# A hybrid decoder step on one core: wide attention pairs in two scored pieces, query tiles in rising order, causal mask written into the forget bias

## The chip, the cores and the metric

One core of a Trainium2 chip. The metric is the device time of one execution in microseconds (us); the kernel before ran in 2418.18 us, the median of 3 runs (2414.43 to 2420.55). Everything is float32.

## What is computed

One inference step of a hybrid decoder layer for a prompt of 1024 tokens and for 8 requests of 8 new tokens each. Only the attention of the prompt matters here. Each block of 128 queries ("query tile", 0 to 7) runs four branches over eight heads of 64 columns: compressed (CMP), selected (SLC) and windowed (WIN) attention of the NSA mixer, and forgetting attention (FOX). With 16 blocks in all, SLC keeps every block and is causal attention over all keys.

```
lc = einsum(q, kc) * scale + tb[bucket(dc)];   pc = masked_softmax(lc, dc >= 0)
ls = einsum(q, kg) * scale + tb[bucket(ds)];   softmax over all keys up to the query
lw = einsum(q, kw) * scale + tb[bucket(dw)];   mask (dw >= 0) & (dw < WINDOW)     # WINDOW 512
o_nsa = g0 * (pc @ vc) + g1 * (ps @ vs) + g2 * (pw @ vw)
l  = einsum(q, k) * scale + cq - ck;           # cumulated log-forget of the query and of the key
o_fox = masked_softmax(l, kpos <= qpos) @ v
```

A row's own `cq` does not change its softmax, so the kernel adds only the key's part, `neg_sums`, and the causal mask.

## The kernel before, in words

The kernel is one program of several stages. The stage in question, `prompt_attention` (L675), goes through 128 pairs (`PAIRS`, L655): two turns (halves of the heads), in each the eight query tiles in `TILE_ORDER` 6, 0, 5, 1, 4, 2, 3, 7, in each tile eight pairs in the fixed `ORDER`: CMP 0, SLC 0, SLC 1, WIN 0, CMP 1, WIN 1, FOX 0, FOX 1. A pair is two heads ("halves", one on each half of TensorE's rows). Its width is its number of keys: 128 (i + 1) for SLC and FOX of tile i, at most 640 for WIN, 8 i + 7 for CMP. A pair over 512 columns is wide (`p.wide`).

A pair goes through five steps on four engines, and each engine's own order is written out by hand:

- TensorE computes the scores (`scores`, L770, matmul at L787) three pairs ahead (`AHEAD`). PSUM has four banks for them, two for each half. A narrow pair takes one bank of each half in turn with its neighbour; a wide pair takes both (512 columns and the rest), so it waits until the logits of the pair before are done, and the pair behind it waits for its own.
- VectorE adds the bias and takes the negated maximum in one custom instruction per half (`logits`, L907). FOX takes two per half: the columns before the diagonal block (L894), then the diagonal block with its own bias tile `diag_fox` (L897), which starts from the first one's minimum.
- ScalarE takes the exponential and its sum (`exps`, L952); VectorE the reciprocal (`invert`, L916); GpSimd multiplies each half by it and by the gate (L1017, semaphore `normed`, one count a half).
- TensorE turns (transposes) the pair's 128-column blocks into PSUM (`turn`, L804), up to four blocks in a chunk; it waits for both halves. ScalarE (L961) and VectorE (L924) copy the chunk to SBUF.
- TensorE multiplies by the values (`weighted_values`, L835 for NSA, L826 for FOX) one and two pairs behind the second pair of a branch; ScalarE copies the outputs (L968, L970).

TensorE's order for pair p is: turn of the first chunk, scores of p + 3, turn of the second chunk, values. VectorE's: copy of the first chunk, logits of p + 3, reciprocal of p + 2, copy of the second chunk.

`diag_fox` (two buffers) is made by GpSimd (`set_diagonal`, L999): the forget bias's diagonal block plus the causal mask, once a tile ahead of WIN 0. SyncE loads the biases: at the start those of turn 0, and at the end of turn 0, each once its last reader is through, those of turn 1. Behind them its queue holds the gate rows, the page numbers, eight copies of `neg_past`, constants, `neg_rows` (L759), and only then the loads for the next stage.

## Time and profile before

| | |
|---|---|
| median of 3 runs | 2418.18 us (2414.43 to 2420.55) |
| profiled execution | 2415.19 us, its span 2413.4 us |
| granted TensorE clock over the span | 0.994 |
| TensorE busy | 2315.4 us, 96% of the span |
| VectorE, ScalarE, GpSimd busy | 1210.4, 551.5, 830.9 us |
| the stage of the change | 341.5 to 729.5 us of the span |

In the profile, PE is TensorE's matmuls, PEld its weight loads, DVE VectorE, ACT ScalarE, POOL GpSimd, SP SyncE. A float32 matmul stands as two passes, so two matmuls of the code are four of the trace. In the views of lines and timelines a row reads: line, engine, operation, output <- input, shapes, count, then busy time and mean, and in brackets the engine's idle time before it with what ended it.

### The profile page before, as it was taken

What the parts mean: (1) busy time and instruction counts of PE and PEld (TensorE: products, weight loads), DVE (VectorE), ACT (ScalarE), POOL (GpSimd) and SP (SyncE); (2) the same over time, 40 slices, a digit from 0 to 9 for tenths busy, and PEclk for the clock granted to TensorE, in tenths of its full rate; (3) what the DMA queues carried; (4) which work ended last, traced back from release to release, by engine and by line L of the source; (5) the groups of instructions that cost most, each with busy time, mean ns of one, the idle gap of its engine ahead of it and who ended that gap; (6) DMA issues with size and microseconds to landing.
All of it is one profiled execution on the core that took longest, in us unless ns stands there. A gap on an engine that the chain in (4) does not pass through costs nothing.

```text
span 2413.4 us, 32493 instructions
## 1 busy us (share of the span) xinstructions
PE 2315.4 (96%) x11863; PEld 1504.4 (62%) x11863; DVE 1210.4 (50%) x3019; ACT 551.5 (23%) x1328; POOL 830.9 (34%) x874
## 2 busy tenths in 40 slices
PE   9999997888888999999999999999999999999999
PEld 4544664545546777688886468888888874443343
DVE  4876626666662444523323784333334325229765
ACT  0001016666662333111111221111011010001131
POOL 0000004544553000565662444333333337203531
PEclk9999999999999999999999999999999999999999
DMA  5423820021038886632225101111111116444201
GB/s 186 107 80 85 279 97 37 2 93 49 2 98 220 243 233 176 202 88 86 72 88 161 66 31 53 36 54 36 36 53 36 36 62 207 160 143 146 75 18 57
DMA packets 185960, 240.37 MB, mean 100 GB/s; under 512 B 53435, under 2 KB 128833, under 8 KB 184265
## 3 DMA queue, kind: packets, MB, share of 16 engines
q1 hardware_dynamic: 181018, 218.99, 29.6%
q0 software_dynamic: 3616, 9.73, 1.2%
q10 hardware_dynamic: 1168, 9.58, 1.2%
q8 instruction: 95, 1.56, 0.3%
q14 instruction: 63, 0.52, 0.1%
HBM read 216.18 MB, written 37.99 MB: 105 GB/s over the span
## 4 chain that ended last, share of the span: by engine, by line
PE 56%; DVE 2%; ACT 1%; issue 0%; DVEq 0%; ACTq 0%
PE ps L2227 36%; PE ps L2391 11%; PE ps L2280 5%; PE ps L2448 2%; PE ps L2378 1%; DVE xT L153 1%; PE ps L2456 1%; ACT xT L2501 0%; PE ps L2284 0%; DVE arena L2979 0%; ACT arena L2598 0%; DVE stats L2653 0%; PE ps L2323 0%; DVE xT L1382 0%; DVE queries L2982 0%
## 5 line engine op out<-in xcount | busy, mean ns | idle before, releaser
L2227 PE MATMUL ps<-xT,arena 128*128 128x272 f32 x1920 | 472.7, 393 | 1.8 <-DVE arena L1384 1.8
L2227 PEld LDWEIGHTS ps<-xT,arena 128*128 128x128 f32 x1920 | 363.9, 190 | 77.5 <-DVE arena L1384 2.3
L2227 PE MATMUL ps<-queries,arena 128*128 128x272 f32 x1312 | 331.6, 393 | 1.8 <-DVE queries L2794 1.0
L2227 PEld LDWEIGHTS ps<-queries,arena 128*128 128x128 f32 x1312 | 249.0, 190 | 54.0 <-DVE queries L2794 1.4
L236 PE MATMUL ps<-arena,xT 128*128 128x512 f32 (+1 forms) x512 | 199.2, 552 | 0.8 <-issue 0.8
L952 ACT ACTIVATE arena<-arena 128x640 f32<-128x640 f32 (+15 forms) x256 | 164.3, 642 | 70.6 <-DVE arena L907 41.0
L1017 POOL TENSOR_SCALAR arena<-arena,gates 128x55 f32<-128x55 f32 (+15 forms) x192 | 122.8, 649 | 160.3 <-DVE arena L916 160.1
L236 PEld LDWEIGHTS ps<-arena,xT 128*128 128x128 f32 x512 | 98.2, 192 | 101.4 <-issue 94.5
L787 PE MATMUL ps<-arena,queries 64*128 64x512 f32 (+11 forms) x704 | 126.5, 460 | 26.2 <-DVE arena L907 16.4
L2227 PE MATMUL ps<-arena 128*128 128x272 f32 x576 | 147.8, 393 | 0.0
L2391 PE MATMUL ps<-arena 128*128 128x512 f32 x312 | 140.6, 599 | 0.0
L2391 PE MATMUL ps<-xT,arena 128*128 128x512 f32 x304 | 131.7, 592 | 0.0
L804 PE MATMUL ps<-ident,arena 64*128 64x64 f32 (+4 forms) x1760 | 92.4, 233 | 37.6 <-POOL arena L1017 24.9
L804 PEld LDWEIGHTS ps<-ident,arena 64*128 64x128 f32 (+4 forms) x1760 | 70.9, 140 | 90.4 <-POOL arena L1017 50.6
L2227 PEld LDWEIGHTS ps<-arena 128*128 128x128 f32 x576 | 109.3, 190 | 22.9 <-issue 0.5
L153 DVE STREAM_TRANSPOSE xT<-arena 32x256 f32<-32x256 f32 x264 | 115.0, 436 | 8.5 <-DMA arena<-in_x_all 4.5
L907 DVE CUSTOM_DVE_ANT_0 arena<-ps,arena 128x55 f32<-128x55 f32 (+15 forms) x192 | 96.1, 538 | 39.9 <-PE ps L787 39.6
L924 DVE COPY xT<-ps 128x512 f32<-128x512 f32 (+11 forms) x176 | 82.9, 480 | 59.3 <-PE ps L804 58.9
L3114 POOL TENSOR_TENSOR arena<-arena 128x1088 f32<-128x1088 f32 x22 | 54.2, 2485 | 163.1 <-DVE arena L2809 159.0
L2280 PE MATMUL ps<-arena 128*128 128x512 f32 x256 | 110.3, 592 | 0.0
L2391 PEld LDWEIGHTS ps<-arena 128*128 128x128 f32 x312 | 57.5, 190 | 81.2 <-issue 78.5
L458 PE MATMUL ps<-xT,queries 128*128 128x363 f32 (+1 forms) x336 | 106.5, 478 | 0.0
(345 smaller groups left out, 3250.2 us busy)
## 6 DMA issues: line engine op xcount, KB each, us to landing
arena<-in_cache_fox_kv SPq DMA_DIRECT2D x72, 256.0 KB, 4.7
arena<-in_w_ffn_down SPq DMA_DIRECT2D x68, 256.0 KB, 3.6
arena<-in_w_in SPq DMA_DIRECT2D x16, 1024.0 KB, 5.3
xT<-in_w_ffn_down SPq DMA_DIRECT2D x64, 256.0 KB, 3.7
xT<-in_cache_fox_kv SPq DMA_DIRECT2D x56, 256.0 KB, 6.1
arena<-in_cache_nsa_kv SPq DMA_DIRECT2D x64, 192.0 KB, 8.0
arena<-in_w_ffn_up SPq DMA_DIRECT2D x11, 1024.0 KB, 5.4
arena<-in_w_ffn_gate SPq DMA_DIRECT2D x11, 1024.0 KB
```

The lines of the kernel that those rows point to most:

```text
L153: ins = nc.vector.transpose(out[q * 32:(q + 1) * 32, :, z * 32:(z + 1) * 32], rows[z * 32:(z + 1) * 32, :].rearrange("p (c w) -> p c w", c ...
L236: mm = pe.matmul(ps[:, bank_of(i, n), 0:b - a], keep.xT[:, c, t0:t0 + m], w_rows[:, c, a:b], start=(c == 0), stop=(c == KD - 1))
L458: mm = pe.matmul(ps[:, first + b, 0:n], query_place(keep, kind, g)[:, c, :], keep.xT[:, c, t0:t0 + n], start=(c == 0), stop=(c == KD - 1))
L787: mm = pe.matmul(scores_at(p, half, s, w), q, keys, start=True, stop=True)
L804: mm = pe.transpose(ps[0:w, turn_bank(p, c, r), (2 * x + half) * HD:(2 * x + half + 1) * HD], probs_of(p, half, s, w)[rows], keep.ident[ro ...
L907: nc.vector.tensor_tensor_reduce(dst, scores_at(p, half), bias, -1.0, FLOOR, ALU.add, ALU.min, low).then_inc(logits_done, 1)
L924: nc.vector.tensor_copy(turned_of(p)[0:w, t0:t0 + m, :, p.j, HD:P], ps[0:w, turn_bank(p, c, 1), 0:m * P].rearrange("p (t h q) -> p t h q", ...
L952: nc.scalar.activation(x, x, ACT.Exp, bias=nmax[:, p.n % 4, half, 0:1], scale=-1.0, accum_out=sums[:, p.n % 4, half:half + 1]).then_inc(ex ...
L1017: nc.gpsimd.tensor_scalar(x, x, sums[:, p.n % 4, half:half + 1], gate, ALU.mult, ALU.mult).then_inc(normed, 1)
L2227: mm = pe.matmul(ps[:, first + BANK_OF[z], 0:PIECE], weight[:, j, :], moving[:, j, :], start=(j == 0 and z in (1, 6, 5, 7)), stop=(j == kk ...
L2280: mm = pe.matmul(ps[:, q + n, :], mergedT[:, c, t0:t0 + m], at.w_out[:, c, cols], start=(c == 0), stop=(c == KD - 1))
L2391: mm = pe.matmul(ps[:, (0 if z in (1, 2, 7, 4) else 4) + i, :], left[:, i * P:(i + 1) * P], moving, start=(j == 0 and z in (1, 6, 5, 7)), ...
```

## The change

The scores of a wide pair are made in two equal pieces. Each piece has one bank for each half and takes the two banks in turn with the piece before it, narrow pairs being one piece. VectorE takes both halves of the first piece, then both of the second, which starts from the first one's minimum. The query tiles go 0 to 7. `diag_fox` is gone: GpSimd adds the mask to the diagonal block in `bias_fox` itself, ahead of SLC 1 and no longer of WIN 0, and when FOX of that tile is through, SyncE loads these 128 columns of the forget bias anew, four loads a tile, 56 in all. A turn waits for one half at a time and goes through all its blocks for the first half before those for the second.

```diff
+        half = -(-self.width // 2)
+        self.pieces = [(0, half), (half, self.width - half)] if self.width > 512 else [(0, self.width)]
-TILE_ORDER = (6, 0, 5, 1, 4, 2, 3, 7)
+TILE_ORDER = tuple(range(NTP))
+PIECES_BEFORE = [sum(len(q.pieces) for q in PAIRS[:n]) for n in range(NPAIR + 1)]
+def logits_through(n, half=1):
+    return 2 * PIECES_BEFORE[n + 1] - 1 + half
...
+        def scores_at(p, half, c):
+            return ps[:, 2 * half + (PIECES_BEFORE[p.n] + c) % 2, 0:p.pieces[c][1]]
...
+            def restore_fox(turn):
+                for i in range(NTP - 1):
+                    sp.wait_ge(logits_done, logits_through(pair_no(turn, i, FOX, 1)))
+                    for half in range(2):
+                        for j in range(2):
+                            row = io["neg_sums"][4 * turn + 2 * j + half:4 * turn + 2 * j + half + 1, i * P:(i + 1) * P]
+                            sp.dma_start(bias_fox[:, half, j, i * P:(i + 1) * P],
+                                         bass.AP(row.tensor, row.offset, [[0, P], [1, P]])).then_inc(fox_restored, 16)
...
+                    restore_fox(0)
...
             sp.dma_start(ahead.neg_c, io["neg_rows"][0:P, :]).then_inc(keep.neg_c_in, 16)
+            restore_fox(1)
...
             def scores(p):
-                wait_for = p.n if p.wide or (p.n and PAIRS[p.n - 1].wide) else p.n - 1
-                if wait_for > 0:
-                    pe.wait_ge(logits_done, 2 * wait_for)
-                pieces = split(p.width)
-                for s, w in pieces:
+                for c, (s, w) in enumerate(p.pieces):
+                    before = PIECES_BEFORE[p.n] + c
+                    if before >= 2:
+                        pe.wait_ge(logits_done, 2 * (before - 1))
...
-                        mm = pe.matmul(scores_at(p, half, s, w), q, keys, start=True, stop=True)
-                        if s + w == p.width:
-                            mm.then_inc(scores_ready, 1)
+                        pe.matmul(scores_at(p, half, c), q, keys, start=True, stop=True).then_inc(scores_ready, 1)
...
-                if c == 0:
-                    pe.wait_ge(normed, 2 * p.n + 2)
...
-                for x, (kt, s, w) in enumerate(p.tiles[t0:t0 + m]):
-                    for half in range(2):
+                for half in range(2):
+                    if c == 0:
+                        pe.wait_ge(normed, 2 * p.n + half + 1)
+                    for x, (kt, s, w) in enumerate(p.tiles[t0:t0 + m]):
...
+                if p.j == 0 and p.branch == FOX and p.i:
+                    dve.wait_ge(fox_restored, 64 * (p.turn * (NTP - 1) + p.i))
+                for c, (s, w) in enumerate(p.pieces):
+                    for half in range(2):
+                        dve.wait_ge(scores_ready, 2 * (PIECES_BEFORE[p.n] + c) + half + 1)
+                        if c:
+                            dve.wait_ge(logits_done, 2 * PIECES_BEFORE[p.n] + half + 1)
...
+                        low, least = nmax[:, p.n % 4, half, 0:1], nmax[:, p.n % 4, half, 1:2]
+                        nc.vector.tensor_tensor_reduce(probs_of(p, half, s, w), scores_at(p, half, c), bias, -1.0, least if c else FLOOR,
+                                                       ALU.add, ALU.min, low if c == len(p.pieces) - 1 else least).then_inc(logits_done, 1)
...
-                nc.gpsimd.tensor_tensor(diag_fox[:, p.done % 2], bias_fox[:, :, :, p.i * P:(p.i + 1) * P].rearrange("p h j n -> p (h j) n"),
-                                        causal[:].rearrange("p (o n) -> p o n", o=1).broadcast_to([P, 4, P]),
+                diagonal = bias_fox[:, :, :, p.i * P:(p.i + 1) * P].rearrange("p h j n -> p (h j) n")
+                nc.gpsimd.tensor_tensor(diagonal, diagonal, causal[:].rearrange("p (o n) -> p o n", o=1).broadcast_to([P, 4, P]),
                                         ALU.add).then_inc(diag_ready, 1)
...
-                if p.branch == WIN and p.j == 0:
+                if p.branch == SLC and p.j == 1:
                     set_diagonal(p)
```

TensorE, the scores of the two FOX pairs of tile 6, before (L787 is scores, L804 turns, L835 values of NSA):

```order
L787 MATMUL ps<-arena,queries 128x512 x2
L787 MATMUL ps<-arena,queries 128x384 x2
L804 MATMUL ps<-ident,arena 128x64 x4
L835 MATMUL ps<-xT,arena 64x256 x8
L804 MATMUL ps<-ident,arena 55x64 x4
L787 MATMUL ps<-arena,queries 128x512 x2
L787 MATMUL ps<-arena,queries 128x384 x2
L835 MATMUL ps<-xT,arena 64x256 x6
```

and of the change (L802 is scores, L817 turns, L848 values of NSA):

```order
L802 MATMUL ps<-arena,queries 128x448 x4
L817 MATMUL ps<-ident,arena 128x64 x4
L848 MATMUL ps<-xT,arena 64x256 x8
L817 MATMUL ps<-ident,arena 55x64 x4
L802 MATMUL ps<-arena,queries 128x448 x4
L848 MATMUL ps<-xT,arena 64x256 x6
```

The 896 columns are cut into two equal pieces of 448; the scores keep their place among turns and values.

TensorE at the first pairs of the second tile of turn 0, before (tile 0 behind tile 6; L826 is values of FOX):

```order
L804 MATMUL ps<-ident,arena 7x64 x4
L787 MATMUL ps<-arena,queries 128x128 x2
L826 MATMUL ps<-xT,arena 64x128 x14
L804 MATMUL ps<-ident,arena 128x64 x4
L787 MATMUL ps<-arena,queries 128x7 x2
L826 MATMUL ps<-xT,arena 64x128 x14
```

and of the change (tile 1 behind tile 0; L839 is values of FOX):

```order
L817 MATMUL ps<-ident,arena 15x64 x4
L802 MATMUL ps<-arena,queries 128x256 x2
L839 MATMUL ps<-xT,arena 64x128 x2
L817 MATMUL ps<-ident,arena 128x64 x8
L802 MATMUL ps<-arena,queries 128x15 x2
L839 MATMUL ps<-xT,arena 64x128 x2
```

The large tile's values, 14 matmuls a head pair, no longer stand between the turns of a small tile.

SyncE from the constants of turn 1 on, the change:

```order
L772 DMA arena<-in_c_newmask 64x8
L774 DMA arena<-neg_rows 128x1088
L729 DMA arena<-neg_sums 128x128 x28
L1317 DMA arena<-in_nsa_cmp_w 128x16x128
L1318 DMA arena<-in_nsa_cmp_w 128x64
```

The 28 loads of turn 1 (four each behind tiles 0 to 6) stand behind everything that turn 1's start issues, and ahead of the next stage's weights, which already waited for tile 7.

## Rows read from the trace of the kernel before

**Rows 1.** Windows, tiles 6 to 7 of turn 1: length, each engine busy, clock, DMA, GB/s
```profile
542.10:570.10 28.00, 23.66 (x307) 15.86 (x307) 19.10 (x65) 18.69 (x46) 14.50 (x17) 1.00 0.33 103
570.10:587.00 16.90, 14.33 (x186) 9.72 (x184) 9.51 (x53) 10.85 (x48) 7.60 (x17) 1.00 0.01 1
587.00:611.50 24.50, 18.35 (x216) 11.36 (x214) 16.68 (x63) 16.77 (x45) 13.70 (x18) 1.00 0.01 2
611.50:629.10 17.60, 15.51 (x198) 9.76 (x196) 11.44 (x61) 12.17 (x47) 8.83 (x18) 1.00 0.01 2
629.10:652.00 22.90, 18.61 (x214) 11.34 (x212) 16.00 (x63) 16.11 (x47) 12.76 (x17) 1.00 0.00 1
652.00:670.60 18.60, 16.78 (x210) 9.81 (x208) 13.27 (x61) 13.44 (x44) 10.20 (x17) 1.00 0.01 2
670.60:691.40 20.80, 17.45 (x198) 9.16 (x196) 15.87 (x59) 14.99 (x43) 11.48 (x17) 1.00 0.01 2
691.40:719.40 28.00, 21.82 (x252) 13.42 (x251) 18.14 (x52) 18.03 (x40) 15.40 (x17) 0.96 0.62 178
...
sum 388.00, PE 323.87 PEld 197.85 DVE 247.16 ACT 248.48 POOL 190.67; mean PE 17.99 PEld 10.99 DVE 13.73 ACT 13.80 POOL 10.59
```

**Rows 2.** Who waited for whom, TensorE's matmuls, 353.9 to 729.5: us, times, longest
```profile
PE ps L804 <- POOL arena L1017: 24.9, 44, 1.1
PE ps L787 <- DVE arena L907: 15.8, 18, 1.8
PE ps L787 <- DVE arena L897: 8.9, 15, 0.8
```

**Rows 3.** Timeline, pair FOX 1 of tile 7, turn 0: start, us, instruction
```profile
528.22 1.99 PE L787 MATMUL ps<-arena,queries 64*128 64x512 f32 x8 [0.82 <-DVE arena L897]
530.23 1.09 DVE L894 CUSTOM_DVE_ANT_0 arena<-ps,arena 128x896 f32<-128x896 f32 x1 [1.62 <-PE ps L787]
531.64 1.09 DVE L894 CUSTOM_DVE_ANT_0 arena<-ps,arena 128x896 f32<-128x896 f32 x1
532.01 0.71 PE L804 MATMUL ps<-ident,arena 64*128 64x64 f32 x16
533.19 0.43 PE L787 MATMUL ps<-arena,queries 64*128 64x55 f32 x4 [0.46 <-DVE arena L897]
```

**Rows 4.** Groups by line and form, 341 to 730: busy us, mean ns
```profile
L907 DVE CUSTOM_DVE_ANT_0 arena<-ps,arena 128x512 f32<-128x512 f32 x16 | 10.4, 689 | 2.6 <-PE ps L787 2.6
L907 DVE CUSTOM_DVE_ANT_0 arena<-ps,arena 128x1024 f32<-128x1024 f32 x8 | 9.5, 1222 | 4.5 <-PE ps L787 4.5
L924 DVE COPY xT<-ps 128x512 f32<-128x512 f32 x68 | 46.3, 684 | 37.3 <-PE ps L804 37.3
L952 ACT ACTIVATION_READ_ACCUMULATOR arena<-arena 128x1 f32 x256 | 48.4, 189 | 0.0
L952 ACT ACTIVATE arena<-arena 128x128 f32<-128x128 f32 x24 | 9.6, 399 | 0.1
L961 ACT COPY xT<-ps 128x128 f32<-128x128 f32 x36 | 9.3, 258 | 5.8 <-PE ps L804 5.4
```

**Rows 5.** Windows, interior of tile 0, turn 1: length, PE, PEld, DVE, ACT, POOL
```profile
578.70:583.20 4.50, 3.57 (x46) 2.19 (x46) 3.35 (x25) 4.13 (x21) 2.40 (x7) 1.00 0.00 2
```

**Rows 6.** SyncE's timeline at the turns' change; last row: landing of the causal load, L718
```profile
533.16 1.75 SPq L734 DMA_DIRECT2D arena<-neg_sums  x4
...
560.94 0.59 SPq L759 DMA_DIRECT2D arena<-neg_rows  x1
...
DMA to landing us min/median/max: 2.1/2.1/2.1
```

**Rows 7.** Windows of TensorE around a fall of the clock, and the scores within it
```profile
532.70:536.10 3.40, 1.90 (x30) 1.00 0.51 173
536.10:539.50 3.40, 3.40 (x20) 0.50 0.93 271
...
536.12 3.30 PE L787 MATMUL ps<-arena,queries 64*128 64x512 f32 x8
```

More of the change, by code:

```diff
@@ L659 @@
 TURNED_BEFORE = [sum(len(q.chunks) for q in PAIRS[:n]) for n in range(NPAIR + 1)]
-FOX_SPLITS = [sum(q.branch == FOX and q.i > 0 for q in PAIRS[:n]) for n in range(NPAIR + 1)]
+PIECES_BEFORE = [sum(len(q.pieces) for q in PAIRS[:n]) for n in range(NPAIR + 1)]
 TURN_BANKS = (4, 5, 7)
@@ L702, in prompt_attention @@
             "raw_in_r", "neg_c_in", "const_in_r", "filled_in", "queries_ready", "neg_c_ready")
-        def scores_at(p, half, s=0, w=None):
-            base = half * 1024 + (0 if p.wide else (p.n % 2) * 512)
-            return bank[:, base + s:base + s + (p.width if w is None else w)]
+        def scores_at(p, half, c):
+            return ps[:, 2 * half + (PIECES_BEFORE[p.n] + c) % 2, 0:p.pieces[c][1]]
         def probs_of(p, half, s=0, w=None):
@@ L885, in logits @@
                     dve.wait_ge(diag_ready, p.done + 1)
-                for half in range(2):
-                    dve.wait_ge(scores_ready, 2 * p.n + half + 1)
-                    dst = probs_of(p, half)
-                    low = nmax[:, p.n % 4, half, 0:1]
-                    if p.branch == FOX:
-                        first = p.width - P
-                        part = nmax[:, p.n % 4, half, 1:2]
-                        if first:
-                            nc.vector.tensor_tensor_reduce(dst[:, 0:first], scores_at(p, half, 0, first), bias_fox[:, half, p.j, 0:first],
-                                                           -1.0, FLOOR, ALU.add, ALU.min, part).then_inc(half_max, 1)
-                            dve.wait_ge(half_max, 2 * FOX_SPLITS[p.n] + half + 1)
-                        nc.vector.tensor_tensor_reduce(dst[:, first:], scores_at(p, half, first, P), diag_fox[:, p.done % 2, 2 * half + p.j, :],
-                                                       -1.0, part if first else FLOOR, ALU.add, ALU.min, low).then_inc(logits_done, 1)
-                        continue
-                    if p.branch == SLC:
-                        bias = bias_slc[:, half, p.j, T - p.width:T]
-                    elif p.branch == WIN:
-                        bias = bias_win[:, half, p.j, WINDOW + P - p.width:WINDOW + P]
-                    else:
-                        first = T - P + 31 - p.i * P
-                        bias = bias_slc[:, half, p.j, first:first + 16 * (p.width - 1) + 1:16]
-                    nc.vector.tensor_tensor_reduce(dst, scores_at(p, half), bias, -1.0, FLOOR, ALU.add, ALU.min,
-                                                   low).then_inc(logits_done, 1)
@@ new lines, in logits @@
+                if p.j == 0 and p.branch == FOX and p.i:
[5 more added lines that the diff above has]
+                            dve.wait_ge(logits_done, 2 * PIECES_BEFORE[p.n] + half + 1)
+                        if p.branch == FOX:
+                            bias = bias_fox[:, half, p.j, s:s + w]
+                        elif p.branch == SLC:
+                            bias = bias_slc[:, half, p.j, T - p.width + s:T - p.width + s + w]
+                        elif p.branch == WIN:
+                            first = WINDOW + P - p.width + s
+                            bias = bias_win[:, half, p.j, first:first + w]
+                        else:
+                            first = T - P + 31 - p.i * P
+                            bias = bias_slc[:, half, p.j, first:first + 16 * (w - 1) + 1:16]
+                        low, least = nmax[:, p.n % 4, half, 0:1], nmax[:, p.n % 4, half, 1:2]
+                        nc.vector.tensor_tensor_reduce(probs_of(p, half, s, w), scores_at(p, half, c), bias, -1.0, least if c else FLOOR,
+                                                       ALU.add, ALU.min, low if c == len(p.pieces) - 1 else least).then_inc(logits_done, 1)
@@ L949, in exps @@
             def exps(p, half):
-                act.wait_ge(logits_done, 2 * p.n + half + 1)
+                act.wait_ge(logits_done, logits_through(p.n, half))
                 x = probs_of(p, half)
```

23 lines of the change are left out of this document (10 added, 13 removed).

## The prediction

> **What bounds the kernel now.** I read the table of windows over the prompt attention first, to see which engine fills each query tile, then the list of who waited for whom, then the timeline of one wide pair, and last SyncE's queue at the change of turns. [rows 1] are the eight tiles of turn 1 in the old order 6, 0, 5, 1, 4, 2, 3, 7, ahead of them the start, behind them the drain. The stage runs from 341.5 to 729.5, 388.0 us; TensorE is busy 323.9 of it and no other engine over 249. It never fills a tile: 18.35 of 24.5 us in tile 5, 14.33 of 16.9 in tile 0. So the stage is TensorE's work plus the gaps in it, 388.0 - 323.9 = 64.1 us. [rows 2] name the gaps: 24.9 us for GpSimd's normalisation (44 times), 15.8 + 8.9 = 24.7 us for the logits on VectorE (33 times). The other 14.5 are small, copies out of the turning banks above all.
>
> [rows 3] show the second kind, the pair FOX 1 of tile 7. TensorE starts its scores at 528.22 (1.99 us for all eight passes), VectorE starts at 530.23, when the last piece is there, needs 1.41 us for each half (530.23 to 531.64), so until 533.05, and only then, at 533.19, do the next pair's scores start, though they are 0.43 us long: all four score banks belonged to the wide pair. That loop is 2.0 + 2.8 + 0.15 = 5.0 us a pair, whatever TensorE does meanwhile. From here on "wide" is a pair of more than 512 columns: six of eight pairs in tiles 4 to 7, 48 in all.
>
> **The change, part by part.**
>
> *Two pieces, each with its own bank.* Piece c of a pair waits only for the piece two before it. Scores of the next pair's first piece can be written while VectorE is at this pair's second, and VectorE starts after half the scores (1.0 us, half of the 1.99 of [rows 3]). TensorE's work is the same columns. VectorE's instructions: half of a FOX pair at 1024 columns was 896 + 128 in 1.41 us and becomes 512 + 512, 2 x 0.689 = 1.38; half of an SLC pair was one of 1.222 and becomes 1.38 too [rows 4]. So FOX pairs stay as they are, the other wide pairs cost VectorE 0.3 us more each, and narrow FOX pairs lose one instruction a half. VectorE is busy 247 of 388: I cost all this at nothing, covered by TensorE's turns and values. If that cover were gone, VectorE's own 2.8 of logits and two copies of 0.68 would make a pair of 1024 take 4.1 us, still less than 5.0. Of the 24.7 us I take four fifths as gone: **-20** (bounds 0 and -24.7). What is late next is the wait for the normalised half.
>
> *Turns behind GpSimd's first half.* The end of a turn group then lies half its length behind GpSimd's second half: 0.71 us for sixteen passes [rows 3], so 0.35 saved, and some 0.15 where the group is four (an estimate). At 44 waits with a mean of 0.3 that is 13 us; where the next wait (banks, copies) ends last it brings nothing. I take half: **-7** (bounds 0 and -13).
>
> *Tiles 0 to 7 in order.* Now a small tile's gaps are filled with the values of the large one ahead of it; in the new order tile 0 stands beside tile 1. [rows 5] is the interior of tile 0: ScalarE busy 4.13 of 4.5 us, TensorE 3.57. Per pair of 128 columns ScalarE needs two exponentials (399 + 189 ns, 0.1 overlapping) and a copy (258), 1.23 us [rows 4]; with two outputs of some 0.3 eight pairs are 10.4 us. TensorE's own work in tile 0 is near 8. Likewise I put tiles 1, 2 and 3 at 13, 16 and 20, in sum 59, against 49 of their own TensorE work: 10 of gaps, where the four have 16.9 + 17.6 + 18.6 + 20.8 less 14.33 + 15.51 + 16.78 + 17.45, so 9.8, now, of which I count 2.6 (an estimate) under the loop already. That is 3 a turn: **+6** (bounds 0 and +14, the latter if the four run at the 0.78 of [rows 5]).
>
> *Causal part kept in the forget bias.* GpSimd's addition is the same and stands one pair earlier, ahead of SLC 1; one for a tile. SyncE gets 56 loads of 64 KB. In turn 0 it waits there anyway. In turn 1 they stand **behind** its whole chain: forget-bias loads at 533.16, just after the last logits of tile 7 (533.05), gate rows, page numbers, eight copies, constants, and the load at 560.94 [rows 6]. The first reload can go at 561.5, that is 28.4 us after the last logits of turn 0; four issues at 1.75 / 4 = 0.44 each, so the last starts at 29.7, and landing takes 2.1 us by the causal mask's load, which has the same shape, perhaps 4 behind the eight copies: 32 to 34. VectorE wants it for FOX 0 of tile 1. From the last logits until then lie, an estimate from such groups as [rows 3], the rest of tile 7 (two turns of 1.4, the values of WIN and CMP 3.3, three short scores 1.2, 1.2 of waiting: 8.5 us), two pairs with tile 7's values (5.4), six pairs of tile 0 (7) and what of tile 1 is ahead of its FOX, less the lead of three pairs (5): 26 us. VectorE stops for 6 to 8 us, behind it exponentials, normalising and turns. Once a kernel: **+6** (bounds 0, if the small tiles are slower than I think, and +9). The Trainium skill, DMA: Bandwidth & Descriptors, section on the anatomy of one DMA, gives a fixed cost of about 2.0 us; by it the wait would be 6 and not 8; the trace's 2.1 agrees with it.
>
> The stage's end is moved as it is: loads behind the last logits keep their distance to them.
>
> **Sum:** -20 - 7 + 6 + 6 = -15 us. The profiled execution took 2415.2 (span 2413.4), so 2400.2 by it; the median of the runs is 3.0 above, so I forecast **2403**. A second way: a turn has 150 us of TensorE work of its own ((323.9 less some 24 for the last queries and for stretches at the lower clock) / 2), 49 in the small and 101 in the wide tiles. With the wide tiles filled to 0.91, 2 x (59 + 111) + 16 + 4 + 5 + 6 (queries, drain, clock, reload) = 371, -17.
>
> **Rivals.**
> 1. *Nearly all gaps close* (15%). For it: the bank loop also delays the reciprocals that GpSimd waits for, so its 24.9 us may shrink as well. -24 - 15 + 3 + 3 = -33: 2385.
> 2. *The wait moves* (18%): in the wide tiles the turn then waits for the normalised half, VectorE's reciprocal still standing behind the next logits. -10 + 0 + 6 + 6 = +2: 2420. For it: 44 waits for GpSimd beside 33 for VectorE.
> 3. *Slower: the interleaving was worth more than the banks* (13%). Wide tiles, now filled to (18.35 + 18.61 + 23.66 + 21.82) / 103.4 = 0.80, lose the small tiles between them that take up their values. It decides at 101 / s = 119, s = 0.85: below that fill the change loses. At 0.81 it is 125 for 111, +11 after the second sum: 2429. Against it: those values are TensorE work that fills any tile.
> 4. *The clock* (7%). The granted clock fell to 1.2 GHz for a stretch at 536.10 [rows 7], after a stretch in which TensorE had been busy 1.90 of 3.4 us; the same eight passes took 3.30 us in place of 1.99. Small tiles in a row have such gaps again and again. Some ten more stretches, each losing 1.3 us (3.30 - 1.99), are +13, which leaves -2: 2416; at twenty the kernel is slower. The Trainium skill, TensorE: Matmul & The Clock Gate, section on depth-cycling of PSUM banks, reports that short idles while cycling through banks make the clock go back and forth, and that double-buffering in PSUM brought a kernel nothing. By it the gain would be used up; turn 1, with its granted clock at 1.00 through seven of eight tiles [rows 1], speaks against.
>
> That the change does not do what it says can be excluded for the order: the pieces stand there as 448 + 448 where 512 + 384 stood.
>
> **How the numbers follow.** Forecast 47%, rivals 15, 18, 13 and 7. A measurement of this kernel tells 0.3%, 7 us, from no change. Faster by more: 43 of the forecast, 15, and 5 of the rest = 0.63. Within: 4 + 13 + 3 = 0.20. Slower: 0.17. The range takes in rival 1 and reaches nearly to rival 3: 2385 to 2426.
>
> **What would show it.** Right: TensorE's waits for the logits fall from 24.7 to about 5 us, those for GpSimd to 15; tile 7 of turn 1 is filled to 0.9; tile 0 takes some 10.5 us; and in turn 1 VectorE stands 6 us for a load of neg_sums ahead of FOX 0 of tile 1. Wrong: waits for GpSimd above 30 us (rival 2), a fill of the wide tiles below 0.85 (rival 3), a dozen stretches of the clock below 1 (rival 4), or no wait for the reload.

## The result and the profile after

| | before | changed | |
|---|---|---|---|
| median | 2417.65 us (4 runs, 2414.43 to 2420.55) | 2380.23 us (4 runs, 2379.26 to 2382.91) | ratio 0.985 [0.9834, 0.9865] |
| span of the profiled execution | 2413.4 us | 2377.5 us | -35.9 |
| the stage | 389.3 us | 356.8 us | -32.5 |
| of it TensorE idle | 64.1 us | 34.4 us | -29.7 |

The change is 37 us faster, on the side that was forecast, two and a half times as much as the forecast's 15 and outside its range of 2385 to 2426. (The stage is measured from here on to the last matmul of the stage, 1.3 us further than [rows 1], so that all kernels compare.) The stage holds nearly the whole difference of the spans.

The windows of the changed kernel, columns as in [rows 1]: first the whole stage, then tiles 0 to 7 of turn 1, a row each, then tiles 0 to 3 and tiles 4 to 7 together.

```profile
338.50:695.30 356.80, 322.40 (x3680) 203.68 (x3680) 248.17 (x1042) 247.11 (x721) 191.47 (x280) 0.96 0.24 73
...
513.80:529.00 15.20, 14.18 (x194) 9.80 (x190) 8.59 (x53) 10.33 (x48) 7.62 (x18) 1.00 0.27 88
529.00:550.40 21.40, 14.05 (x112) 7.15 (x110) 9.00 (x50) 10.28 (x42) 8.91 (x18) 0.72 0.48 144
550.40:567.00 16.60, 15.30 (x162) 8.13 (x160) 11.66 (x51) 12.75 (x43) 10.25 (x18) 0.95 0.07 17
567.00:584.90 17.90, 16.71 (x198) 9.51 (x196) 13.96 (x55) 14.02 (x43) 11.49 (x18) 1.00 0.07 17
584.90:606.80 21.90, 20.20 (x250) 13.29 (x248) 18.09 (x79) 16.75 (x48) 12.81 (x17) 1.00 0.08 15
606.80:631.30 24.50, 22.78 (x292) 15.33 (x290) 19.86 (x81) 18.59 (x49) 13.69 (x17) 1.00 0.10 12
631.30:658.30 27.00, 25.07 (x320) 16.56 (x317) 21.55 (x81) 19.87 (x49) 14.58 (x17) 1.00 0.04 11
658.30:685.00 26.70, 23.54 (x312) 15.76 (x310) 19.63 (x67) 19.05 (x44) 15.43 (x17) 1.00 0.64 187
...
513.80:584.90 71.10, 60.23 (x656) 34.60 (x654) 43.21 (x207) 47.38 (x173) 38.27 (x69) 0.90 0.24 71
584.90:685.00 100.10, 91.60 (x1154) 60.94 (x1152) 79.12 (x305) 74.25 (x186) 56.52 (x68) 1.00 0.23 59
```

The same row for the whole stage of the kernel before:

```profile
341.50:730.80 389.30, 325.16 (x3680) 198.90 (x3680) 247.16 (x962) 248.48 (x721) 190.67 (x280) 0.97 0.18 58
```

In the wide tiles of turn 1 TensorE was busy 82.4 of 103.4 us before, 0.80 [rows 1]; now 91.6 of 100.1, 0.92. They take up more values (of the tile ahead, now a large one too) and are still shorter. The small ones took 73.9 us with 9.8 us of gaps; now 71.1 with 10.9, and tile 1 alone, 21.4 us with 7.35 of gaps, is the odd one.

Who waited for whom in the stage of the changed kernel, as in [rows 2] (L802 is scores, L817 turns, L917 logits, L1025 normalising, L1008 the mask's addition):

```profile
DVE arena L917 <- PE ps L802: 18.3, 39, 5.0
...
PE ps L817 <- POOL arena L1025: 12.5, 14, 5.7
PE ps L817 <- DVE xT L934: 11.6, 20, 0.8
...
DVE arena L917 <- DMA arena<-neg_sums: 7.1, 1, 7.1
PE ps L817 <- issue: 5.6, 12, 0.7
POOL arena L1008 <- DMA arena<-neg_sums: 4.2, 1, 4.2
```

No row of it has TensorE's scores waiting for logits: the 24.7 us of [rows 2] are gone, all of them. The wait for GpSimd has halved, from 24.9 us in 44 waits to 12.5 in 14, and 5.7 of that is one wait behind the reload. The first row is the other side of the same loop, VectorE's wait for scores. In the kernel before it was 56.0 us:

```profile
DVE arena L907 <- PE ps L787: 39.6, 45, 4.7
...
DVE arena L894 <- PE ps L787: 16.4, 20, 1.6
```

A wide FOX pair of tile 7 in turn 0 (the pair ahead of it starts its scores at 500.64), to be read beside [rows 3]; the last row is the scores of the next, narrow pair:

```profile
504.70 1.94 PE L802 MATMUL ps<-arena,queries 64*128 64x512 f32 x8
505.81 0.69 DVE L917 CUSTOM_DVE_ANT_0 arena<-ps,arena 128x512 f32<-128x512 f32 x1 [0.60 <-PE ps L802]
...
507.71 0.75 DVE L917 CUSTOM_DVE_ANT_0 arena<-ps,arena 128x512 f32<-128x512 f32 x1
...
508.99 0.34 PE L802 MATMUL ps<-arena,queries 64*128 64x7 f32 x4
```

Two things changed in the loop. VectorE starts 1.1 us after the scores start, where it was 2.0; and the scores of this pair start 4.06 us after those of the pair ahead, those of the next pair 4.29 us after (504.70 to 508.99). The same two steps took 5.04 us (from 523.18, FOX 0's scores) and 4.97 before. VectorE's four pieces take 0.69 to 0.75 us each and it stands still only 0.60 us ahead of them. From 500.64 to 508.99 TensorE has no gap at all, where the kernel before had 0.82 and 0.46 us; VectorE is busy 3.93 us of the first step, near the forecast's "4.1 us for a pair of 1024". So in these two pairs TensorE's own work sets the pace, with VectorE nearly full beside it.

The reload in turn 1: SyncE's queue and the VectorE, GpSimd and TensorE instructions that came late.

```profile
508.49 1.78 SPq L748 DMA_DIRECT2D arena<-neg_sums  x4
...
536.73 0.59 SPq L774 DMA_DIRECT2D arena<-neg_rows  x1
537.36 9.03 SPq L729 DMA_DIRECT2D arena<-neg_sums  x8
542.90 0.43 DVE L917 CUSTOM_DVE_ANT_0 arena<-ps,arena 128x256 f32<-128x256 f32 x1 [7.07 <-DMA arena<-neg_sums]
543.86 1.10 POOL L1025 TENSOR_SCALAR arena<-arena,gates 128x256 f32<-128x256 f32 x2 [7.53 <-DVE arena L926]
544.56 0.93 PE L817 MATMUL ps<-ident,arena 64*128 64x64 f32 x8 [5.69 <-POOL arena L1025]
```

The first reload starts 28.9 us behind the last logits of turn 0 (28.4 was forecast), VectorE stands 7.07 us for it at FOX 0 of tile 1, GpSimd 7.53 behind that, TensorE 5.69. The clock's mean in that window of tile 1 is 0.72. The four loads of this reload took 3.7 to 4.1 us from issue to landing.

### The profile page after: what moved, and what is told of

Same layout as the page of the kernel before. It is cut to its first block, busy times and chain, and to the rows that moved or that the text cites. A ratio compares the mean times of both kernels' runs of the same rounds, so it can differ in the third digit from the quotient of the medians.

```text
span 2377.5 us, 32725 instructions
## 1 busy us (share of the span) xinstructions
PE 2309.8 (97%) x11863; PEld 1509.2 (63%) x11863; DVE 1209.7 (51%) x3099; ACT 550.4 (23%) x1328; POOL 834.3 (35%) x874
## 4 chain that ended last, share of the span: by engine, by line
PE 57%; DVE 2%; ACT 1%; issue 0%; DVEq 0%; ACTq 0%
PE ps L2235 36%; PE ps L2399 11%; PE ps L2288 5%; PE ps L2456 2%; PE ps L2386 1%; DVE xT L153 1%; PE ps L2464 1%; ACT xT L2509 0%; PE ps L2292 0%; DVE arena L2987 0%; ACT arena L2606 0%; DVE stats L2661 0%; PE ps L2331 0%; DVE xT L1390 0%; DVE queries L2990 0%
## 5 line engine op out<-in xcount | busy, mean ns | idle before, releaser
L2235 PEld LDWEIGHTS ps<-xT,arena 128*128 128x128 f32 x1920 | 363.9, 190 | 77.5 <-DVE arena L1392 2.3
L917 DVE CUSTOM_DVE_ANT_0 arena<-ps,arena 128x320 f32<-128x320 f32 (+13 forms) x352 | 155.1, 488 | 26.9 <-PE ps L802 18.3
L1025 POOL TENSOR_SCALAR arena<-arena,gates 128x7 f32<-128x7 f32 (+15 forms) x192 | 123.3, 656 | 129.6 <-DVE arena L926 129.4
L817 PEld LDWEIGHTS ps<-ident,arena 64*128 64x128 f32 (+4 forms) x1760 | 75.6, 139 | 89.2 <-issue 57.9
L817 PE MATMUL ps<-ident,arena 64*128 64x64 f32 (+4 forms) x1760 | 97.3, 234 | 32.1 <-POOL arena L1025 12.5
L802 PE MATMUL ps<-arena,queries 64*128 64x320 f32 (+13 forms) x704 | 127.1, 462 | 1.0 <-DVEq L382 1.0
L2399 PEld LDWEIGHTS ps<-xT,arena 128*128 128x128 f32 x304 | 57.8, 190 | 72.7 <-issue 72.7
```

Of the source, the lines that this page charges most:

```text
L802: pe.matmul(scores_at(p, half, c), q, keys, start=True, stop=True).then_inc(scores_ready, 1)
L817: mm = pe.transpose(ps[0:w, turn_bank(p, c, r), (2 * x + half) * HD:(2 * x + half + 1) * HD], probs_of(p, half, s, w)[rows], keep.ident[ro ...
L917: nc.vector.tensor_tensor_reduce(probs_of(p, half, s, w), scores_at(p, half, c), bias, -1.0, least if c else FLOOR, ALU.add, ALU.min, low ...
L1025: nc.gpsimd.tensor_scalar(x, x, sums[:, p.n % 4, half:half + 1], gate, ALU.mult, ALU.mult).then_inc(normed, 1)
L2235: mm = pe.matmul(ps[:, first + BANK_OF[z], 0:PIECE], weight[:, j, :], moving[:, j, :], start=(j == 0 and z in (1, 6, 5, 7)), stop=(j == kk ...
L2399: mm = pe.matmul(ps[:, (0 if z in (1, 2, 7, 4) else 4) + i, :], left[:, i * P:(i + 1) * P], moving, start=(j == 0 and z in (1, 6, 5, 7)), ...
```

## The experiments

Three theories stood at the start. **A**: the loop over the score banks cost far more than TensorE's own waits for it, and its removal is nearly the whole gain. **B**: the loop gave what the forecast said, and the turns behind one half gave the rest. **C**: the new order brings gain of its own where small tiles stood between large ones. First the pieces, the turns and the order alone, each put into the kernel before, and the first two together, then parts taken out of the changed kernel. In the table, "to before" is against the runs of the kernel before that were made beside it (medians 2416.74 for e1 to e4, 2417.53 for e5 to e8, 2418.84 for e9 to e12); the stage's length, TensorE's busy time, the gaps (the difference of the two) and the mean clock are from the row of windows of each profiled execution.

| run | kernel | median | to before | ratio | stage | busy | gaps | clock |
|---|---|---|---|---|---|---|---|---|
| | before | 2417.65 | | | 389.3 | 325.2 | 64.1 | 0.97 |
| | changed | 2380.23 | -37.4 | 0.985 [0.9834, 0.9865] | 356.8 | 322.4 | 34.4 | 0.96 |
| e1 | before, pieces | 2385.74 | -31.0 | 0.988 [0.9863, 0.9896] | 362.0 | 317.9 | 44.1 | 0.99 |
| e2 | before, turns by half | 2412.70 | -4.0 | 0.9979 [0.9966, 0.9991] | 388.9 | 338.8 | 50.1 | 0.95 |
| e3 | before, order 0 to 7 | 2413.01 | -3.7 | 0.997 [0.9953, 0.9988] | 388.2 | 333.1 | 55.1 | 0.94 |
| e4 | before, pieces and turns | 2379.84 | -36.9 | 0.9852 [0.9836, 0.9869] | 355.0 | 322.0 | 33.0 | 0.99 |
| e5 | changed, turns by both | 2384.46 | -33.1 | 0.9865 [0.9849, 0.9882] | 364.1 | 324.5 | 39.6 | 0.94 |
| e6 | changed, old order | 2377.73 | -39.8 | 0.9833 [0.981, 0.9856] | 356.4 | 324.6 | 31.8 | 0.98 |
| e7 | changed, old bank rule | 2415.46 | -2.1 | 0.999 [0.9978, 1.0001] | 391.3 | 340.8 | 50.5 | 0.93 |
| e8 | changed, early loads | 2374.61 | -42.9 | 0.9822 [0.9799, 0.9845] | 350.2 | 321.8 | 28.4 | 0.96 |
| e9 | changed, VectorE starts late | 2399.57 | -19.3 | 0.9919 [0.9902, 0.9935] | 373.4 | 328.3 | 45.1 | 0.96 |
| e10 | e4 and order | 2383.47 | -35.4 | 0.9851 [0.9836, 0.9866] | 355.5 | 321.6 | 33.9 | 0.97 |
| e11 | changed, again | 2381.73 | -37.1 | 0.9846 [0.9831, 0.9862] | 355.2 | 323.6 | 31.6 | 0.95 |
| e12 | e8 again | 2378.15 | -40.7 | 0.9836 [0.982, 0.9852] | 347.0 | 318.4 | 28.6 | 0.97 |

What the span holds beside the stage lies between 2020.0 and 2026.5 us in these profiles, without any tie to the edit, and differs by 4 us between the two profiles of the changed kernel. So one stage length says no more than its own few us, and a difference below some 3 us of the whole is not read as a sign.

The clock column is of one execution each. Every run has its own mean over the whole span, and these say something else in places: 0.992 before (41 runs) and in e2, 0.988 in e3 and e7, 0.996 to 0.997 in e1, e4 and e6, 0.993 in the changed kernel, e5, e8 and e10, 0.990 to 0.991 in e9, e11 and e12. How much of a time goes with it can be estimated from the 19 runs of the kernel before beside e1 to e4, from 2413.34 us at 0.994 to 2429.18 at 0.986: a line through them loses 1.7 us for each 0.001.

### e1: the pieces alone

```diff
-        self.wide = self.width > 512
+        half = -(-self.width // 2)
+        self.pieces = [(0, half), (half, self.width - half)] if self.width > 512 else [(0, self.width)]
...
-                wait_for = p.n if p.wide or (p.n and PAIRS[p.n - 1].wide) else p.n - 1
+                for c, (s, w) in enumerate(p.pieces):
+                    before = PIECES_BEFORE[p.n] + c
+                    if before >= 2:
+                        pe.wait_ge(logits_done, 2 * (before - 1))
```

Old order, turns and `diag_fox` stay; the diagonal block of a FOX pair keeps its own instruction in the last piece.

> Before with the two pieces and their bank rule alone (old order of tiles, diag_fox kept, FOX's diagonal still in its own instruction, turns behind both halves). Theory A, the bank loop carried nearly all of the gain, because it also delayed the reciprocals that GpSimd waits for: 26 to 34 us faster than before, TensorE's waits for GpSimd down from 24.9 to under 12 us. Theory B, the loop gave its own 24.7 us less a fifth, as the prediction had it, and the half-wise turns gave more than thought: 18 to 22 us faster, waits for GpSimd still above 20 us. Theory C, the new order of tiles brought a gain of its own: under 15 us faster.

It measured -31.0 us, in A's range. Stage and waits of e1 (L807 is turns, L792 scores):

```profile
340.40:702.40 362.00, 317.87 (x3680) 195.41 (x3680) 258.86 (x1154) 246.89 (x721) 190.72 (x280) 0.99 0.19 62
```
```profile
PE ps L807 <- POOL arena L1027: 19.7, 38, 1.1
PE ps L807 <- DVE xT L934: 11.9, 24, 0.8
```

The gaps fell by 20.0 us and TensorE's busy time by 7.3. So the forecast's -20 was the size of the gaps to within a tenth of a us, but not for its reasons: all but 0.5 of the 24.7 us of waits for logits went, the wait for GpSimd gave another 5.2 (19.7 for 24.9; A had wanted it under 12, so that side of A misses), and the waits for copies took up a part, 11.9 us for VectorE's alone, where it was 6.3. VectorE's own wait for scores fell from 56.0 us to 13.5. What the forecast left out is the busy time: the same 3680 passes take 7.3 us less, with the clock at 0.99 for 0.97. Over all runs e1 has 0.996 and the kernel before 0.992; at 1.7 us for each 0.001 some 8 of the 31 us go with the clock (an estimate). Why the clock is higher no run shows.

### e2: the turns alone

```diff
-                if c == 0:
-                    pe.wait_ge(normed, 2 * p.n + 2)
...
-                for x, (kt, s, w) in enumerate(p.tiles[t0:t0 + m]):
-                    for half in range(2):
+                for half in range(2):
+                    if c == 0:
+                        pe.wait_ge(normed, 2 * p.n + half + 1)
+                    for x, (kt, s, w) in enumerate(p.tiles[t0:t0 + m]):
```

> Before with only the turns waiting for one half at a time. Theory A: 3 to 7 us faster. Theory B: 13 to 18 us faster. Theory C: under 5 us.

-4.0 us, so B falls; the number lies in A's range and in C's. The wait that the edit is about shrank by far more than that, and the trace of e2 shows where it went (L804 is turns, L787 scores, L907 and L897 logits):

```profile
340.20:729.10 388.90, 338.76 (x3680) 207.27 (x3680) 247.66 (x962) 247.93 (x721) 190.67 (x280) 0.95 0.17 58
```
```profile
PE ps L787 <- DVE arena L907: 16.8, 19, 1.8
PE ps L787 <- DVE arena L897: 8.7, 15, 0.8
PE ps L804 <- POOL arena L1017: 7.3, 24, 0.7
```

The wait for GpSimd fell from 24.9 to 7.3 us, more than was forecast, and the gaps by 14.0; the busy time rose by 13.6, with a mean clock of 0.95 for 0.97 in these two executions. The clock is not all of it: over ten runs e2 has the 0.992 of the kernel before, and in tile 3 of turn 1, at a clock of 1.00 in both traces, the same 198 passes are busy 18.01 us for 17.45 while the gaps fall from 3.35 to 2.28. My reading, which no run tests: TensorE started its turns sooner and was through with the pair no earlier, since the loop over the banks, whose waits stand unchanged (16.8 + 8.7), set its end.

### e3: the order alone

```diff
-TILE_ORDER = (6, 0, 5, 1, 4, 2, 3, 7)
+TILE_ORDER = tuple(range(NTP))
```

> Before with only the tile order 0 to 7. Theories A and B: 3 to 10 us slower, with more stretches at the lower clock. Theory C: 8 to 15 us faster.

-3.7 us where a loss of 6 was forecast; no theory had this range. The windows of e3's turn 1, tiles 0 to 3 and tiles 4 to 7:

```profile
537.40:605.90 68.50, 58.23 (x662) 33.36 (x661) 46.43 (x227) 48.53 (x173) 38.12 (x68) 0.94 0.18 60
605.90:718.20 112.30, 96.15 (x1144) 61.71 (x1142) 76.22 (x244) 74.34 (x184) 56.35 (x68) 0.98 0.16 46
```

Against [rows 1] (73.9 and 103.4 us) the small tiles get 5.4 us shorter and the wide ones 8.9 longer: the values move and take their time with them. The gaps in the small tiles are 10.3 us, where they were 9.8 (12.1 for 9.7 in turn 0); those in the wide ones fall from 21.0 to 16.2 (from 21.7 to 15.2 in turn 0). The busy time grows by most of what the gaps lose, and here the clock is lower in all ten runs, 0.988 for 0.992.

### e4: pieces and turns together

The two edits of e1 and e2.

> Before with pieces and half-wise turns, old order, diag_fox kept. Theory A: 30 to 38 us faster, only a few us more than pieces alone. Theory B: 35 us faster, some 15 more than pieces alone. Theory C: 20 us faster, so that the order has to bring the rest of the 37.

-36.9 us: the change's whole result, from two of its four parts, with the old order and `diag_fox`. Beside e1 it is 5.9 us less, so the turns bring near what was forecast (-7). The stage of e4:

```profile
338.10:693.10 355.00, 322.01 (x3680) 198.44 (x3680) 258.70 (x1154) 246.48 (x721) 191.50 (x280) 0.99 0.20 63
```

### e5 and e6: turns or order taken out of the changed kernel

e5 puts back the wait for both halves (e2's edit backwards). e6 puts back the order, with the reloads following it:

```diff
-TILE_ORDER = tuple(range(NTP))
+TILE_ORDER = (6, 0, 5, 1, 4, 2, 3, 7)
...
-                for i in range(NTP - 1):
+                for i in TILE_ORDER[:-1]:
...
-                if p.j == 0 and p.branch == FOX and p.i:
-                    dve.wait_ge(fox_restored, 64 * (p.turn * (NTP - 1) + p.i))
+                if p.j == 0 and p.branch == FOX and p.i != FIRST_TILE:
+                    dve.wait_ge(fox_restored, 64 * (p.turn * (NTP - 1) + p.done % NTP))
```

> The changed kernel with turns waiting for both halves again. Theory A (half-wise turns are worth some 5 us on their own, whatever the banks): 5 us slower than the changed kernel, so 30 to 33 us faster than before. Theory B (they are worth 15): 20 us faster than before.

> The changed kernel with the tiles in the old order 6, 0, 5, 1, 4, 2, 3, 7; the mask still goes into the forget bias and the reloads follow that order, 28 a turn. VectorE's wait for the reload in turn 1 should be gone, since tile 6 comes first and takes 27 us. Theory A (order neutral in itself, its 7 us wait and the lower clock behind it being its whole cost): 40 to 45 us faster than before. Theory C (rising order is a gain once banks are free): 30 us faster or less.

e5 is 4.2 us slower than the changed kernel by the medians, a third sighting of the turns' 4 to 6 us, on old banks and on new. e6 is 2.5 us faster, which can't be told from nothing, and just short of A's 40 to 45 from before; C is out. VectorE's wait for the reload is gone in it, as expected, so that e6 takes away two costs of the forecast, +6 and +6, and gains next to nothing. Its clock is higher than the changed kernel's, 0.9965 for 0.993.

### e7: the old bank rule in the changed kernel

```diff
+                    wide = len(p.pieces) > 1 or (p.n and len(PAIRS[p.n - 1].pieces) > 1)
-                    if before >= 2:
+                    if wide and c == 0:
+                        pe.wait_ge(logits_done, 2 * PIECES_BEFORE[p.n]) if p.n else None
+                    elif not wide and before >= 2:
                         pe.wait_ge(logits_done, 2 * (before - 1))
...
-                        dve.wait_ge(scores_ready, 2 * (PIECES_BEFORE[p.n] + c) + half + 1)
+                        dve.wait_ge(scores_ready, 2 * (PIECES_BEFORE[p.n] + len(p.pieces) - 1) + half + 1)
```

A wide pair and the pair behind it wait again for all logits ahead, and VectorE starts when the last piece is there. Pieces, turns, order and reload stay.

> The changed kernel with the old bank rule for wide pairs: a wide pair and the pair behind it wait until all logits ahead are done, and VectorE starts a wide pair only when its second piece is there; pieces, order, reloads, half-wise turns as in the change. Theory A: only 3 to 12 us faster than before. Theory B or C: 15 us faster or more.

2.1 us faster than before, no difference that can be told, and just under A's 3 to 12; B and C are out. Without the new bank rule and VectorE's early start the other parts together, the cut into pieces among them, bring nothing. Tiles 4 to 7 of turn 1 of e7, and its waits (L805 is scores, L820 turns):

```profile
602.80:717.80 115.00, 97.30 (x1148) 63.21 (x1146) 78.84 (x304) 73.55 (x186) 56.45 (x68) 0.98 0.19 52
```
```profile
DVE arena L920 <- PE ps L805: 55.5, 74, 5.0
...
PE ps L805 <- DVE arena L920: 16.8, 33, 1.1
```

The loop has two sides. TensorE's is 16.8 us; VectorE's is 55.5, where the changed kernel has 18.3 and the kernel before 56.0. The forecast read the first alone. The wide tiles take 115.0 us for 100.1 in turn 1 and 116.8 for 100.5 in turn 0, so 31.2 us of the 34.5 by which e7's stage is longer lie in them.

### e9: the banks as changed, VectorE's start as before

The `dve.wait_ge` line of e7's edit alone: VectorE begins a wide pair when its second piece is there, and TensorE has the new banks.

> The changed kernel, but VectorE starts a wide pair only when its second piece's scores are there. If the gain is that the next pair's scores may be written while VectorE works (bank ownership): at most 4 us slower than the changed kernel. If it is that VectorE starts after half of the scores (1 us a wide pair, 48 of them, when VectorE is late): 10 to 25 us slower than the changed kernel.

-19.3 us, between e7's -2.1 and the -37.1 of the changed kernel beside it (e11). It is 17.8 us slower than the changed kernel, so "at most 4 us slower" is out and "10 to 25 us slower" holds; but the bank rule keeps the other half. Of the 35 us, some 18 go with VectorE's earlier start and some 17 with a bank for each piece. Tiles 4 to 7 of turn 1 and the waits of e9, then two of its instructions:

```profile
592.30:701.90 109.60, 96.26 (x1149) 61.87 (x1146) 78.97 (x304) 73.40 (x186) 56.60 (x68) 0.97 0.20 53
```
```profile
DVE arena L917 <- PE ps L802: 39.1, 65, 5.0
...
PE ps L802 <- DVE arena L917: 2.3, 6, 0.5
```
```profile
511.43 1.94 PE L802 MATMUL ps<-arena,queries 64*128 64x512 f32 x8
513.40 0.69 DVE L917 CUSTOM_DVE_ANT_0 arena<-ps,arena 128x512 f32<-128x512 f32 x1 [0.81 <-PE ps L802]
```

Here TensorE's matmuls hardly wait for logits any more (2.3 us), as in the changed kernel, and yet the wide tiles take 109.6 us and not 100.1. VectorE starts 1.97 us after the scores in place of 1.1, and what hangs on it comes later: the waiting shows up under other names. TensorE's turns wait 12.9 us for ScalarE's copies, a row that the changed kernel does not have. And the weight loads of the scores (PEld) wait 11.3 us for logits, where it is 0.3 in the changed kernel, 23.2 in e7 and 30.0 before: a VectorE that starts late also gives its banks back late. So the 18 us are the price of the late start with all that follows from it, and not of the start without the banks.

### e8, e12, e10 and e11: what the reload costs and what the single bias gives

e8 and e12 are one kernel: SyncE issues the gate rows, page numbers, copies and constants of the next stage (`small_loads`) in turn 0, between the reloads of tiles 5 and 6, so that the first reload of turn 1 has nothing ahead of it.

```diff
             def restore_fox(turn):
                 for i in range(NTP - 1):
+                    if turn == 0 and i == NTP - 2:
+                        small_loads()
```

e10 is e4 with the new order: the change without the mask in the forget bias and its reloads. e11 is the changed kernel itself.

> The changed kernel with SyncE's gate rows, page numbers, copies and constants issued in turn 0 between the reloads of tile 5 and 6, so that in turn 1 the reload of tile 0 goes out at once. If the reload costs what the prediction said (6 us) and the clock's fall behind it 3 to 5 more: 6 to 11 us faster than the changed kernel, 43 to 48 faster than before. If the stall was taken up elsewhere: no faster than the changed kernel.

> Before with pieces, half-wise turns and tiles 0 to 7, but diag_fox kept, so without reloads and with FOX's diagonal in its own instruction. Against the same kernel in the old order (36.9 us faster than before, 6.8 us of its stage at the lower clock): if the order is neutral, 37 us faster than before; if low use of TensorE in small tiles costs clock, 5 to 12 us less, with some 25 us of the stage at the lower clock.

> The changed kernel once more, for a comparison on the same chip as the one with the small loads issued earlier: 37 us faster than before, 7 us of VectorE's time waiting for the reload in turn 1.

> The changed kernel with the small loads issued in turn 0, once more: 5 to 8 us faster than the changed kernel beside it, the reload's wait gone.

e8 is 5.6 us faster than the changed kernel's first median, just short of its 6 to 11; e12 is 3.6 us faster than e11 beside it and misses its 5 to 8. The intervals of e11 and e12 overlap, so by the whole time the reload's cost is likely but not settled. (The profiled execution of e12 is its fastest run, 6.9 us under its median, so its short stage of 347.0 us proves little; e8 has 350.2.) In e11 VectorE's wait for the reload is 5.7 us, not 7. SyncE's queue and the windows of tiles 0 to 3 and 4 to 7 of e12:

```profile
508.14 1.75 SPq L772 DMA_DIRECT2D arena<-neg_sums  x4
525.74 31.02 SPq L731 DMA_DIRECT2D arena<-neg_sums  x12
```
```profile
513.40:576.30 62.90, 57.92 (x656) 34.08 (x654) 43.40 (x207) 47.53 (x173) 38.32 (x69) 0.95 0.12 34
576.30:676.50 100.20, 91.70 (x1154) 61.09 (x1152) 79.18 (x305) 74.36 (x186) 56.59 (x68) 1.00 0.22 57
```

The reload starts at 525.74, when tile 0's FOX is through, and no longer behind the small loads; VectorE waits for no load of neg_sums. The small tiles take 62.9 us (62.6 in e8) for the changed kernel's 71.1 (70.8 in e11), the wide ones the same. So these four profiles agree on some 8 us in the tiles where the reload stands, of which the whole time shows 4 to 6. And e10, which has no reload but two instructions for each FOX half:

```profile
521.50:587.30 65.80, 59.22 (x656) 33.87 (x654) 46.84 (x231) 47.85 (x173) 38.37 (x69) 0.95 0.19 63
587.30:688.30 101.00, 91.89 (x1156) 60.93 (x1154) 82.20 (x337) 74.14 (x186) 56.56 (x68) 1.00 0.17 50
```

e12's small tiles are 2.9 us shorter than e10's, with VectorE busy 43.4 us in them and not 46.8. In turn 0, where no kernel waits for a reload, it is 71.6 us in e10 and 67.3 to 67.7 in the changed kernel, e8, e11 and e12. So the causal part in the forget bias does shorten the small tiles, 3 to 4 us a turn, and the wait for the reload gives it back: e11 and e10 are 1.7 us apart, no difference. With e10 at -35.4, "37 us if the order is neutral" is nearly met and "5 to 12 us less" is not, though the clock did fall as that branch had it, from e4's 0.9965 to 0.993 over all runs.

Between e4 and e10 only the order differs. In the small tiles the gaps grow from 4.1 and 4.2 us (turns 0 and 1) to 8.3 and 6.6; in the wide ones they shrink from 12.5 and 10.9 to 8.6 and 9.1. That is +6.6 and -5.7.

The best kernel tried is thus e8/e12, at 0.9822 [0.9799, 0.9845] and 0.9836 [0.982, 0.9852] of the kernel before. e6 (2377.73) is as good, within what can be told; the two edits together were not tried.

## Why the prediction was wrong in size

**The way it reached its number.** -20 - 7 + 6 + 6 = -15 was set against -37. By the runs the same four terms are -31 (e1), -6 (e4 beside e1), +1.5 or nothing (e10 beside e4, each against the runs of before beside it), -2 or nothing (e11 beside e10). So of the 22 us by which the forecast missed, 11 lie in the first term and 12 in the two costs. Both costs exist in the traces; what failed there is that each edit also brings a gain, which the forecast put at nothing.

**"Two pieces, each with its own bank": -20, measured -31 (e1) to -35 (e7 beside the change).** This is the first step that failed. It took TensorE's waits for logits, 24.7 us, as the whole price of the loop and made them the bound of the gain. They are one side of it. The other, that VectorE starts after half the scores, was read in [rows 3] and costed at nothing, "covered by TensorE's turns and values", because VectorE is busy 247 of 388 us. But an engine's share of the stage doesn't say how often the chain through it is the pace. VectorE stood 56.0 us for scores, and stands 13.5 in e1; it starts a wide pair some 0.9 us sooner, and with the new banks in place that start, with what hangs on it, is worth about 18 us (e9). That e1's gaps fell by just 20.0 us is luck: "of the 24.7 us I take four fifths" was too low, 0.5 is left, and what other waits gave and took happens to make up the rest. The remaining 11 of e1's 31 us are no gap of this stage at all: 7.3 are TensorE's busy time, and over 3 us lie outside the stage by the spans. With some 8 us going with a higher clock (an estimate, above), this part is told by the numbers, not explained.

**"What is late next is the wait for the normalised half."** Half right: in e1 it is TensorE's largest wait left, 19.7 us, but it did not grow. Rival 2 hung on that and is refuted. Rival 1's reason, that the loop also delays the reciprocals, holds for 5.2 of the 24.9 us; its end, 2385, was the nearest of all to the result. Its sum, -24 - 15 + 3 + 3, puts the banks too low and the turns too high.

**"Turns behind GpSimd's first half": -7.** Right in size, a little high: 5.9 (e4 beside e1), 4.2 (e5 beside the change), 4.0 on the old banks (e2). That "where the next wait ends last it brings nothing" is borne out by e2, whose waits for GpSimd fell by 17.6 us for these 4.0; in e4 they fell by 14.8 (19.7 to 4.9) for the 5.9.

**"Tiles 0 to 7 in order": +6, measured none.** The step itself holds: the forecast had the small tiles' gaps grow by 3 us a turn beyond what the banks give, and beside e4 they grow by 4.2 and 2.4 in e10, 6.6 in all. What failed is what it left out: the wide tiles, now next to each other, lose 5.7 us of gaps in the same two kernels (e3 on the old banks: 11.3 us less in the wide ones, 2.9 more in the small). The order does cost clock over all runs: 0.988 for 0.992 (e3), 0.993 for 0.9965 (e10 beside e4, the changed kernel beside e6). The second way had the sum right, 150 us of own work a turn against 149.6 in e12. Its parts, 49 and 101, can't be held against the windows' 58 and 92, since tile 7's trailing values lie in tile 0's window, which takes 15.2 us, filled to 0.93, and not 10.5. Rival 3 put the turning point at a fill of 0.85 in the wide tiles; it is 0.92, so it is refuted. Tile 7 alone, "filled to 0.9", is at 0.88.

**"Causal part kept in the forget bias": +6, measured none.** Every step of the wait came out: 28.9 us for 28.4 to the first reload, 7.07 us at FOX 0 of tile 1 (4.6 to 7.1 in the five profiles of this reload) for "6 to 8". The Trainium skill, DMA: Bandwidth & Descriptors, anatomy of one DMA, gave about 2.0 us of fixed cost, in a section on loads issued by GpSimd; the four loads of this reload, issued by SyncE, took 3.7 to 4.1 us to land. So the measurement decides for the forecast's "perhaps 4", and the 2.1 us of the causal mask's load was too short a guide. What failed is the other side of this term: "narrow FOX pairs lose one instruction a half" was costed at nothing, under the cover of TensorE. In the small tiles it is worth 3 to 4 us a turn, some 7 in both, about what the wait costs.

**Rival 4, the clock.** Refuted as a loss from the change as a whole: 0.993 over the runs of the changed kernel, 0.992 before. Its premise stands in part: the first two tiles of turn 0 have 0.79 and 0.81 in the changed kernel, and the old order has the higher clock each time. The Trainium skill, TensorE: Matmul & The Clock Gate, section on depth-cycling of PSUM banks, tells of a kernel in which short idles, with the banks used in turn, make the clock go back and forth; here the kernels that use them in turn have 0.990 to 0.997 and those that do not 0.988 to 0.992, so this case does not bear it out. The other sentence that the forecast drew on, that double-buffering in PSUM gave no further gain, is not in that section but just ahead of it, on a kernel with few rows (thin M). Here banks used in turn, with VectorE's early start, brought 31 us, and the measurement decides.

**What stays open.** How much of the difference in busy time is the clock, and how much matmuls that stand waiting inside their own row: ends are modelled, and only e2's tile 3, above, shows the second by itself. The 18 and 17 us of e9 come from one order of taking things away; the opposite one, the early start on the old banks, was not tried. Nor was a cut into 512 and the rest with a bank for each piece, so that the equal halves have no number of their own.

## What to carry to other kernels

A wait on the bounding engine that belongs to a loop between two engines was no upper bound for the loop's price here: read the idle time of the partner too (before, 56.0 us of VectorE's beside 24.7 of TensorE's), and ask how much sooner the partner could start if the work came in pieces. Cost an edit on a helper engine by the stretches in which that engine, or the chain through it, is the pace, not by its share of the stage. Where an edit moves work from one stretch to another, look at the gaps of both: here the small tiles lost what the wide ones won. And where an edit makes a small load urgent, look at what its queue still holds: here moving some 30 small issues ahead took away a 7 us wait.

## What the runs showed of the hardware that was not expected

Fewer gaps can stand beside more busy time. e2 closed 14.0 us of TensorE's gaps and lengthened its busy time by 13.6 us on the same 3680 passes; e3 and e7 show the same (gaps 9.0 and 13.6 us less, busy 7.9 and 15.6 us more). In e3 and e7 the clock fell with it, to 0.988 over all their runs from 0.992; in e2 it did not, and in its tile 3 passes at full clock became longer. Fewer gaps beside a higher clock over all runs stand in e1, e4 and e6 alone, with the new banks and the old order. What ties the clock to the gaps is not shown. So a shorter wait in the list of waits is not yet a shorter stage: the row of windows, with length, busy time and granted clock side by side, and the clock of all runs beside that of the one profile, are to be trusted more.

TensorE's weight loads have waits of their own. Before, the loads for the scores waited 30.0 us for logits and the matmuls behind them 24.7; in e9 it is 11.3 and 2.3. The list of the matmuls' waits alone would have had the bank loop closed in e9.
